# Gate and up projections of a two-layer transformer with weights stationary and x moving, on one Trainium2 core

## The chip, the cores and the metric

One core of one Trainium2 (trn2) chip. The time is device microseconds (us) of that core for one launch. Lower is better.

## The reference

A two-layer model on one sequence of 256 tokens, width 1024, fp32. It has four feed-forward stages (two per layer), a sparse-attention mixer in layer 0, a differential-attention mixer in layer 1 and a shared key/value projection between them. Each feed-forward stage is

```python
def post_norm(x, f, g, b):
    return layer_norm(DEEPNORM_ALPHA * x + f, g, b)

def swiglu(x, w_gate, w_up, w_down):
    return (jax.nn.silu(x @ w_gate) * (x @ w_up)) @ w_down

x = post_norm(x, 0.5 * swiglu(x, w_gate, w_up, w_down), g, b)
```

with w_gate and w_up of 1024 x 2816 and w_down of 2816 x 1024. Only these stages change.

## The kernel before

The 256 tokens are two tiles of 128 (tile 0 and 1, `tok` in the code). fp32 products are made of fp32r parts: a weight w is split as w_hi + w_lo, an operand x as x_hi + x_lo, and a product is x_hi w_hi + x_hi w_lo + x_lo w_hi, three matmuls into the same PSUM bank (`three`, lines 1448 to 1450).

**Weights** come in units of 1 MB (128 partitions x 2048 fp32). SyncE loads a unit into one of four slots of `raw` (line 439); ScalarE rounds it to w_hi (line 664, waits for the load and until the slot's old unit is used); VectorE subtracts to get w_lo (line 962) and frees the raw slot. TensorE waits for lo_ready of a unit and counts unit_used after its last reading. All four work through one list of units; in a feed-forward stage that starts at unit n0 it has 22 units of gate and up and 11 of down. Gate and up columns come in groups of 512: five full groups (0 to 4) of four units (gate rows 0 to 511, gate rows 512 to 1023, the same of up), then one last group of 256 columns in two units, each with 256 gate and 256 up columns of half of the rows.

**Gate and up, before** (`columns_unit`, line 1452): x is stationary, turned (features on partitions, `xt_hi`, `xt_lo`, 128 x 128 per feature tile and token tile), and 512 weight columns move. A unit takes 4 feature tiles x 3 matmuls for one token tile. TensorE runs a group for tile 0, then for tile 1, then the next group for tile 0, with acc banks 0, 1 for gate and up of tile 0 and 2, 3 for tile 1. The outcome has tokens on partitions. ScalarE takes silu of the gate bank (line 713), VectorE multiplies with 0.5 and the up bank into `h_nat` (line 1033), TensorE turns it in blocks of up to four 128 x 128 transposes into a trb bank (`turn_h`, lines 1565 and 1498), ScalarE copies that to `ht_hi` (line 717) and VectorE subtracts to `ht_lo` (line 1038). Turning the h of one tile stands in the middle of the next tile's matmuls. A feed-forward stage has 12 such blocks: ten of four transposes, two of two.

**Down** (`rows_unit`): ht_hi, ht_lo stationary, the weight rows move, in unit groups 0-2, 3-6 and 7-10, each for tile 0 (acc 0, 1), then tile 1 (acc 2, 3). The norm follows on VectorE, ScalarE and GpSimd, tile 0's beside tile 1's matmuls. The last unit of the last stage is run in two quarters of 256 columns (`last_quarters`, line 1627).

PSUM has eight banks of 512 fp32: acc 0 to 3, trb 0, 1, aux 0, 1. The order of work on each engine is written out by hand; the full groups in the middle of a stage are a hardware loop. A handful of lines elsewhere matter for the prediction: line 1821 (attention scores, 512 columns that lie in two stretches of 256), line 1729 (30-column matmuls), line 1187 (VectorE adds 120 elements read from PSUM at a step of 16 elements), lines 1128 and 1235 (reductions), and line 977 (the low part of a turned x, which TensorE waits for).

Of the kernel before, what the change touches and what calls it, by code (L numbers as in the profile page):

```python
# [26 lines left out]
P = 128  # L27
# [113 lines left out]
def count_events():  # L141
# [8 lines left out]
    for stage in STAGES:  # L150
        groups = G_FULL + 2 if stage.startswith("ffn") else 2 if stage in ("nsa_in", "kv") else 1
        for g in range(groups):
            for tok in range(TOKS):
                fill[stage, g, tok] = e
                e += 1
# [7 lines left out]
    for stage in STAGES:  # L163
        if stage.startswith("ffn"):
            for g in range(G_FULL + 1):
                turn.extend([("h", stage, g, 0), ("h", stage, g, 1)])
# [38 lines left out]
def units_through(stage, g):  # L205

    if stage.startswith("ffn"):
        in_stage = min(4 * (g + 1), UNITS_GU) if g <= G_FULL else UNITS_FFN
    else:
        in_stage = 4 * (g + 1)  # L210
# [4 lines left out]
N_UNITS = UNIT_OF["ffn3"] + UNITS_FFN  # L215

# [14 lines left out]
def build_program(nc, x_in, x_turned, const, squares_in, w_gate_up, w_downs, ln_g, ln_b, w_in, w_out_a,  # L231
                  cmp_pos, cmp_w1, cmp_b1, cmp_w2, w_kv, w_q, lambdas, subln_g, w_out_b, out):
    with ExitStack() as ctx:
# [12 lines left out]
        xt_hi = sb("xt_hi", [P, KT, SEQ], F32R)  # L246
        xt_lo = sb("xt_lo", [P, KT, SEQ], F32R)
# [85 lines left out]
        aux = ctx.enter_context(nc.psum_tensor("aux", [P, 2, 512], F32))  # L333
        score_bank = [acc[:, 0], acc[:, 1], aux[:, 0]]
# [26 lines left out]
        silu_done = sem("silu_done")  # L361
        tr_full = sem("tr_full")
# [66 lines left out]
        def _(sp):  # L429
# [11 lines left out]
            def load_ffn(stage):  # L441
# [9 lines left out]
                def group(g, peeled):  # L451
                    for j in range(4):
                        load(n0 + j, source(g, j), None if peeled else g * 4 + (n0 + j - SLOTS + 1))
# [26 lines left out]
                for half in range(2):  # L480
                    load(n0 + 4 * G_FULL + half, rows(w_gate_up[i], half * 512, 4, 2 * full, 512))
# [175 lines left out]
        def _(act):  # L657
# [50 lines left out]
            def ffn_stage(stage, pending):  # L708
                n0, e0, t0 = UNIT_OF[stage], FILL_OF[stage, 0, 0], TURN_OF["h", stage, 0, 0]
                pending()  # L710

                def silu(tok, c):
                    act.activation(sil[:, tok, 0:c], acc[:, 2 * tok, 0:c], ACT.Silu).then_inc(silu_done, 1)  # L713

                def h_high(t, bank, g, tok, k):
                    act.wait_ge(tr_full, t + 1)
                    act.activation(ht_hi[:, bass.ds(4 * g, k), tok * P:(tok + 1) * P],  # L717
                                   trb[:, bank, 0:k * P].rearrange("p (k c) -> p k c", c=P),
                                   ACT.Copy).then_inc(tr_hi, 1)

                if stage == "ffn0":
                    act.wait_ge(unit_used, n0 + 2)
                    act.wait_ge(masks_ready, 2)
                    silu(0, 512)
                    silu(1, 512)
                    split_units(n0 + 4, n0 + 8)
                    for tok in range(TOKS):
                        h_high(t0 + tok, (t0 + tok) % 2, 0, tok, 4)
                with act.Fori(1 if stage == "ffn0" else 0, G_FULL - 1) as g:
                    act.wait_ge(tile0_full, g + TILE0_FILLS[stage, 0])  # L730
                    silu(0, 512)
                    for j in range(4):
                        n = n0 + 4 + j
                        if j == 3:
                            act.wait_ge(unit_used, 4 * g + (n0 + 4))
                            silu(1, 512)
                        split_unit(n, n % SLOTS, g * 16 + 16 * (n // SLOTS + 1), g * 4 + (n - SLOTS + 1))
                    h_high(2 * g + t0, t0 % 2, g, 0, 4)
                    h_high(2 * g + (t0 + 1), (t0 + 1) % 2, g, 1, 4)
                for g in (G_FULL - 1, G_FULL):  # L740
                    c = 512 if g < G_FULL else HALF
                    filled(act, stage, g, 0)
                    silu(0, c)
                    n = n0 + 4 * (g + 1)
                    split_units(n, n + c // 128 - 1)
# [1326 lines left out]
```

## Time and profile before

| | |
|---|---|
| runs | 1024.5, 1027.33, 1029.98 us |
| median | 1027.33 us |
| profiled execution: span, first to last instruction | 1024.2 us |
| profiled execution: its own time around the span | not shown |
| mean granted TensorE clock over the span | 0.997 |
| TensorE matmul busy | 1008.7 us (98%) |
| TensorE weight load busy (beside the matmuls) | 839.5 us (82%) |
| VectorE busy | 581.7 us (57%) |
| ScalarE busy | 480.3 us (47%) |
| GpSimd busy | 108.2 us (11%) |
| moved from HBM | 177.81 MB, 175 GB/s over the span |

PE is the TensorE matmul, PEld its weight load, DVE VectorE, ACT ScalarE, POOL GpSimd, SP SyncE. The matmuls are pipelined: a matmul's duration is its latency, and the next one starts long before it has ended, so rates are read from the differences of start times. PEclk is the granted TensorE clock as a share of 2.4 GHz. The granted clock has two levels, 1.2 and 2.4 GHz. Idle time of an engine is given with what ended it. A few per cent of the matmul records can be missing.

### The profile page before, as it was taken

Reading aid. Unit: us, or ns where it says so; the run is one execution under the profiler, and the core shown is the slowest. Engines: PE = TensorE matmul, PEld = TensorE weight load, DVE = VectorE, ACT = ScalarE, POOL = GpSimd, SP = SyncE. Lnnn points to the kernel's source line nnn. Section 1 sums busy time; section 2 is a strip of 40 time slices with the busy share of each in tenths; the row PEclk is TensorE's granted clock in tenths of the full one; section 3 lists DMA queues with packets and bytes.
Section 4 is the critical chain, followed back from the end, with each engine's and each line's share of the span. In section 5 each row is a group of like instructions: output and inputs, shape, how many; then the busy total and the mean of one; then the engine's idle time right before and its main releaser. Section 6 shows DMA issues by size and latency. Waiting matters only on the chain.

```text
span 1024.2 us, 12688 instructions
## 1 busy us (share of the span) xinstructions
PE 1008.7 (98%) x4970; PEld 839.5 (82%) x4970; DVE 581.7 (57%) x585; ACT 480.3 (47%) x650; POOL 108.2 (11%) x141
## 2 busy tenths in 40 slices
PE   9999999999999999999999999999998999999997
PEld 7888888888788888888888888888887888888885
DVE  6655443765856654463575554563588774555444
ACT  7443442445673544452453434452467655554330
POOL 0010000223920100000022000000025110000000
PEclk9999999999999999999999999999999999999999
DMA  9676544650312755445447655455442364455431
GB/s 336 236 258 251 197 175 171 196 215 1 112 55 86 249 200 202 166 171 199 164 165 238 223 197 203 164 173 196 164 164 83 115 212 167 164 193 211 170 123 42
DMA packets 75836, 179.48 MB, mean 175 GB/s; under 512 B 3264, under 2 KB 5456, under 8 KB 75792
## 3 DMA queue, kind: packets, MB, share of 16 engines
q1 hardware_dynamic: 73312, 170.21, 47.5%
q0 software_dynamic: 2480, 8.66, 2.5%
q8 instruction: 31, 0.51, 0.2%
q14 instruction: 13, 0.11, 0.0%
HBM read 177.81 MB, written 1.05 MB: 175 GB/s over the span
## 4 chain that ended last, share of the span: by engine, by line
PE 94%; DVE 3%; ACT 2%; DMA 0%; issue 0%; POOL 0%; POOLq 0%; SPq 0%; DVEq 0%; ACTq 0%
PE acc L1448 27%; PE acc L1450 27%; PE acc L1449 27%; PE trb L1498 5%; PE acc L1685 2%; ACT norm_gb L775 1%; PE acc L1551 1%; PE acc L1554 1%; PE acc L1555 1%; PE acc L1821 1%; PE aux L1729 1%; DMA raw<-ffn_gate_up 0%; ACT y L795 0%; PE acc L1927 0%; DVE neg_max L1128 0%
## 5 line engine op out<-in xcount | busy, mean ns | idle before, releaser
L962 DVE TENSOR_TENSOR w_lo<-raw,w_hi 128x2048 fp32r<-128x2048 f32 x148 | 337.7, 2284 | 209.0 <-ACT w_hi L664 208.8
L664 ACT ACTIVATE w_hi<-raw 128x2048 fp32r<-128x2048 f32 x148 | 282.2, 1907 | 197.8 <-PE acc L1450 195.0
L1448 PE MATMUL acc<-w_hi,xt_hi 128*128 128x512 f32 x896 | 355.6, 397 | 0.2 <-DVE xt_lo L977 0.2
L1450 PE MATMUL acc<-w_hi,xt_lo 128*128 128x512 f32 x896 | 348.2, 389 | 0.0
L1449 PE MATMUL acc<-w_lo,xt_hi 128*128 128x512 f32 x896 | 347.6, 388 | 0.0
L1450 PEld LDWEIGHTS acc<-w_hi,xt_lo 128*128 128x128 f32 x896 | 168.1, 188 | 35.4
L1448 PEld LDWEIGHTS acc<-w_hi,xt_hi 128*128 128x128 f32 x896 | 168.4, 188 | 32.5 <-issue 1.1
L1449 PEld LDWEIGHTS acc<-w_lo,xt_hi 128*128 128x128 f32 x896 | 168.6, 188 | 31.5
L1448 PE MATMUL acc<-w_hi,ht_hi 128*128 128x512 f32 x352 | 137.4, 390 | 0.0
L1449 PE MATMUL acc<-w_lo,ht_hi 128*128 128x512 f32 x352 | 136.8, 389 | 0.0
L1450 PE MATMUL acc<-w_hi,ht_lo 128*128 128x512 f32 x352 | 136.8, 389 | 0.0
L547 POOL TENSOR_SCALAR rstd<-total 128x1 f32<-128x1 f32 x11 | 11.4, 1040 | 735.0 <-ACT aux L705 735.0
L1450 PEld LDWEIGHTS acc<-w_hi,ht_lo 128*128 128x128 f32 x352 | 66.1, 188 | 13.7
L1449 PEld LDWEIGHTS acc<-w_lo,ht_hi 128*128 128x128 f32 x352 | 66.1, 188 | 13.5
L1448 PEld LDWEIGHTS acc<-w_hi,ht_hi 128*128 128x128 f32 x352 | 66.1, 188 | 13.5
L717 ACT ACTIVATE ht_hi<-trb 128x512 f32 (+2 forms) x48 | 26.7, 556 | 106.8 <-PE trb L1498 106.8
L1038 DVE TENSOR_TENSOR ht_lo<-trb,ht_hi 128x512 f32 (+2 forms) x48 | 30.5, 642 | 70.9 <-ACT ht_hi L717 70.9
L713 ACT ACTIVATE y<-acc 128x512 f32<-128x512 f32 (+1 forms) x48 | 26.9, 563 | 70.0 <-PE acc L1450 69.7
L1033 DVE SCALAR_TENSOR_TENSOR y<-y,acc 128x512 f32<-128x512 f32 (+1 forms) x48 | 30.7, 639 | 39.6 <-ACT y L713 39.6
L705 ACT ACTIVATE aux<-y,total 128x1024 f32<-128x1024 f32 x11 | 12.3, 1120 | 53.8 <-DVE total L1014 53.8
L676 ACT ACTIVATE xt_hi<-trb 128x512 fp32r<-128x512 f32 x24 | 13.2, 596 | 40.5 <-PE trb L1498 40.5
L1498 PEld LDWEIGHTS trb<-id_r,y 128*128 128x128 f32 x200 | 24.9, 139 | 7.5 <-DVE y L993 0.6
(216 smaller groups left out, 811.2 us busy)
## 6 DMA issues: line engine op xcount, KB each, us to landing
raw<-ffn_gate_up SPq DMA_DIRECT2D x84, 1024.0 KB, 5.3
raw<-ffn_w_down SPq DMA_DIRECT2D x44, 1024.0 KB, 4.8
raw<-w_kv SPq DMA_DIRECT2D x8, 1024.0 KB, 5.1
raw<-w_in SPq DMA_DIRECT2D x6, 1024.0 KB, 5.7
raw<-ffn_gate_up SPq DMA_DIRECT2D x16, 256.0 KB, 6.3
raw<-w_out_a SPq DMA_DIRECT2D x4, 1024.0 KB, 4.8
raw<-w_q SPq DMA_DIRECT2D x4, 1024.0 KB, 5.0
raw<-w_out_b SPq DMA_DIRECT2D x4, 1024.0 KB, 5.4
```

Source lines behind the costliest of these rows:

```text
L664: act.activation(w_hi[:, slot, 0:k * c], raw[:, slot, 0:k * c], ACT.Copy).then_inc(hi_ready, 1)
L676: act.activation(dst, turned, ACT.Copy).then_inc(tr_hi, 1)
L713: act.activation(sil[:, tok, 0:c], acc[:, 2 * tok, 0:c], ACT.Silu).then_inc(silu_done, 1)
L717: act.activation(ht_hi[:, bass.ds(4 * g, k), tok * P:(tok + 1) * P], trb[:, bank, 0:k * P].rearrange("p (k c) -> p k c", c=P), ACT.Copy).t ...
L962: dve.tensor_tensor(w_lo[:, slot, 0:k * c], raw[:, slot, 0:k * c], w_hi[:, slot, 0:k * c].bitcast(F32), ALU.subtract).then_inc(lo_ready, 1)
L1033: dve.scalar_tensor_tensor(h_nat[:, tok, 0:c], sil[:, tok, 0:c], 0.5, up, ALU.mult, ALU.mult).then_inc(acc_free, 1)
L1038: dve.tensor_tensor(ht_lo[:, bass.ds(4 * g, k), tok * P:(tok + 1) * P], trb[:, bank, 0:k * P].rearrange("p (k c) -> p k c", c=P), ht_hi[:, ...
L1448: pe.matmul(out_ap, s_hi, hi, start=first, stop=False)
L1449: pe.matmul(out_ap, s_hi, lo, start=False, stop=False)
L1450: return pe.matmul(out_ap, s_lo, hi, start=False, stop=last)
L1498: ins = pe.transpose(trb[:, bank, j * P:(j + 1) * P], b, ident)
L1685: ins = pe.matmul(acc[:, 2 + m, (h % per_turn) * width:(h % per_turn + 1) * width], turned_probs[:, j % 2, k * P:(k + 1) * P], v_of(h, m, ...
```

## The change

In each feed-forward stage only group 0 is run as before. All the rest of gate and up is run with the weights stationary: a 128 x 128 block of w_hi is loaded, and 512 columns move over it, x_hi and x_lo of both token tiles (two stretches of 256); then the same block of w_lo is loaded and the 256 columns of x_hi move over it, into the first half of the same bank. xt_hi and xt_lo become one tensor for this. A bank then has 128 hidden columns on its partitions and in its free dimension the x_hi half (256 tokens) and the x_lo half. VectorE adds the two halves with a tensor_reduce, two banks (1024 fp32 in, 512 out) per instruction: the gates to `sil`, where ScalarE takes silu in place, the ups to `h_nat`, where VectorE multiplies. The result is already turned: ScalarE copies it from SBUF to ht_hi, VectorE subtracts to ht_lo, without a transpose. The group of 256 columns moves from the end to right behind group 0, on SyncE too. Its gates use aux 0, 1 and its ups acc 0, 1; full groups use trb 0, 1 and acc 0, 1 for gates and aux 0, 1 and acc 2, 3 for ups. The numbers of semaphore counts, turns and fills follow.

The core of the diff:

```diff
-        xt_hi = sb("xt_hi", [P, KT, SEQ], F32R)
-        xt_lo = sb("xt_lo", [P, KT, SEQ], F32R)
+        xt = sb("xt", [P, 2, KT, SEQ], F32R)
+        xt_hi, xt_lo = xt[:, 0], xt[:, 1]
...
+        half_gate, half_up = [aux[:]], [acc[:, 0:2]]
+        full_gate, full_up = [trb[:], acc[:, 0:2]], [aux[:], acc[:, 2:4]]
```

SyncE, the order of the loads:

```diff
                     group(0, True)
+                for half in range(2):
+                    load(n0 + 4 + half, rows(w_gate_up[i], half * 512, 4, 2 * full, 512))
                 with sp.Fori(1, G_FULL) as g:
                     group(g, False)
                 if stage == "ffn0":
                     for tok in range(TOKS):
                         load_x(tok)
-                for half in range(2):
-                    load(n0 + 4 * G_FULL + half, rows(w_gate_up[i], half * 512, 4, 2 * full, 512))
```

ScalarE:

```diff
+                split_units(n0 + 8, n0 + 9)
+                wide_silus(1, s0 + 1)
+                wide_high(1, s0 + 1, 4 * G_FULL)
+                split_units(n0 + 9, n0 + 10)
+                with act.Fori(1, G_FULL) as g:
                     for j in range(4):
+                        n = n0 + 6 + j
+                        if j == 1:
+                            wide_silus(2, 2 * g + s0)
                         if j == 3:
+                            wide_high(2, 2 * g + s0, 4 * g)
                         split_unit(n, n % SLOTS, g * 16 + 16 * (n // SLOTS + 1), g * 4 + (n - SLOTS + 1))
```

VectorE:

```diff
+                def summed(to, pairs, done):
+                    for part, banks in enumerate(pairs):
+                        dve.tensor_reduce(to[:, part].rearrange("p (b s) -> p b s", s=SEQ),
+                                          banks.rearrange("p b (a s) -> p b s a", a=2), AX.X, ALU.add).then_inc(done, 1)
+
+                def wide_gates(pairs, used):
+                    dve.wait_ge(unit_used, used)
+                    summed(sil, pairs, gate_summed)
+
+                def wide_products(pairs, used, count):
+                    dve.wait_ge(unit_used, used)
+                    summed(h_nat, pairs, up_summed)
+                    for part in range(len(pairs)):
+                        dve.wait_ge(wide_silu, count + part)
+                        dve.wait_ge(up_summed, count + part)
+                        dve.scalar_tensor_tensor(h_nat[:, part], sil[:, part], 0.5, h_nat[:, part], ALU.mult,
+                                                 ALU.mult).then_inc(wide_gated, 1)
...
+                split_units(n0 + 8, n0 + 9)
+                wide_gates(half_gate, n0 + 6)
+                wide_products(half_up, n0 + 6, s0 + 1)
+                wide_low(1, s0 + 1, 4 * G_FULL)
+                split_units(n0 + 9, n0 + 10)
+                with dve.Fori(1, G_FULL) as g:
                     for j in range(4):
+                        n = n0 + 6 + j
+                        if j == 1:
+                            wide_gates(full_gate, 4 * g + (n0 + 4))
                         if j == 3:
+                            wide_products(full_up, 4 * g + (n0 + 6), 2 * g + s0)
+                            wide_low(2, 2 * g + s0, 4 * g)
                         split_unit(n, n % SLOTS, 4 * g + (n + 1))
```

TensorE:

```diff
+            def wide_unit(n, half, banks):
+                hi, lo = weights(w_hi, n), weights(w_lo, n)
+                for b, bank in enumerate(banks):
+                    cols = slice(b * P, (b + 1) * P)
+                    for k in range(4):
+                        kt = 4 * half + k
+                        pe.matmul(bank.rearrange("p (a s) -> p a s", a=2), hi[:, k, cols], xt[:, :, kt, :],
+                                  start=(kt == 0), stop=False)
+                        ins = pe.matmul(bank[:, 0:SEQ], lo[:, k, cols], xt_hi[:, kt, :], start=False, stop=(kt == KT - 1))
+                ins.then_inc(unit_used, 1)
...
+                    group(1, e0 + 1, n0, range(4), columns_unit, {3: lambda: turn_h(0)})
+                for half in range(2):
+                    if half == 1:
+                        if stage == "ffn0":
+                            turn_h(0)
+                        turn_h(1)
+                    pe.wait_ge(lo_ready, n0 + 4 + half + 1)
+                    wide_unit(n0 + 4 + half, half, [aux[:, 0], aux[:, 1], acc[:, 0], acc[:, 1]])
+                for tok in range(TOKS):
+                    copied("h", stage, tok)
+                with pe.Fori(1, G_FULL) as g:
+                    for j in range(4):
+                        n = n0 + 2 + j
+                        if j == 0:
+                            pe.wait_ge(up_summed, s0 + 1)
+                            pe.wait_ge(gate_summed, 2 * g + (s0 - 1))
+                        if j == 2:
+                            pe.wait_ge(up_summed, 2 * g + (s0 - 1))
+                        pe.wait_ge(lo_ready, 4 * g + (n + 1))
+                        wide_unit(n, j % 2, [bank[:, b] for bank in (full_gate, full_up)[j // 2] for b in range(2)])
```

Down waits for gate_summed of the last group (tile 0's banks), up_summed of the last group (tile 1's) and wide_done 3, 7 and 9 of the stage ahead of its three unit groups.

## Rows read from the trace of the kernel before

**Rows 1.** Part 1 of the page (busy), and part 2's row of the clock.

```profile
PE 1008.7 (98%) x4970; PEld 839.5 (82%) x4970; DVE 581.7 (57%) x585; ACT 480.3 (47%) x650; POOL 108.2 (11%) x141
...
PEclk9999999999999999999999999999999999999999
```

**Rows 2.** Part 4 of the page, the chain that ended last, by line.

```profile
PE acc L1448 27%; PE acc L1450 27%; PE acc L1449 27%; PE trb L1498 5%; PE acc L1685 2%; ACT norm_gb L775 1%; PE acc L1551 1%; PE acc L1554 1%; PE acc L1555 1%; PE acc L1821 1%; PE aux L1729 1%; DMA raw<-ffn_gate_up 0%; ACT y L795 0%; PE acc L1927 0%; DVE neg_max L1128 0%
```

**Rows 3.** Windows: busy time in the second feed-forward stage, with clock and DMA share.

```profile
340.00:515.00 175.00, 175.00 (x801) 144.44 (x800) 89.42 (x65) 79.41 (x65) 1.89 (x4) 1.00 0.53 186
```

**Rows 4.** Timeline of PE in ffn0, full groups: start, duration, line, tiles.

```profile
36.71 0.60 PE L1498 MATMUL trb<-id_r,y 128*128 128x128 f32 x4
...
37.07 0.48 PE L1448 MATMUL acc<-w_hi,xt_hi 128*128 128x512 f32 x1
...
37.61 0.40 PE L1450 MATMUL acc<-w_hi,xt_lo 128*128 128x512 f32 x1
...
38.30 0.39 PE L1450 MATMUL acc<-w_hi,xt_lo 128*128 128x512 f32 x1
...
47.82 0.39 PE L1450 MATMUL acc<-w_hi,xt_lo 128*128 128x512 f32 x1
```

**Rows 5.** Timeline of PE in ffn0, a block of two transposes.

```profile
128.03 0.38 PE L1498 MATMUL trb<-id_r,y 128*128 128x128 f32 x2
...
129.41 0.39 PE L1450 MATMUL acc<-w_hi,xt_lo 128*128 128x512 f32 x1
```

**Rows 6.** Timeline of PE, last unit of the kernel, 256 columns, first and last of twelve.

```profile
1015.26 0.28 PE L1448 MATMUL acc<-w_hi,ht_hi 128*128 128x256 f32 x1
...
1016.57 0.28 PE L1450 MATMUL aux<-w_hi,ht_lo 128*128 128x256 f32 x1
```

**Rows 7.** Timeline of PE in the first mixer, lines 1821 and 1729.

```profile
275.86 0.71 PE L1821 MATMUL aux<-nks,nqs 128*128 128x512 f32 x2
276.41 0.29 PE L1825 MATMUL aux<-diag_bf,id_bf 128*128 128x256 bf16 x1
...
220.15 0.97 PE L1729 MATMUL aux<-blk,norm_gb 128*128 128x30 f32 x8
```

**Rows 8.** Timeline of ffn1: the last matmul of tile 0, its reader.

```profile
343.07 0.40 PE L1450 MATMUL acc<-w_hi,xt_lo 128*128 128x512 f32 x1
...
343.51 0.60 ACT L713 ACTIVATE y<-acc 128x512 f32<-128x512 f32 x1
```

**Rows 9.** Timeline of nsa_in: TensorE behind VectorE.

```profile
201.29 1.29 DVE L977 TENSOR_TENSOR xt_lo<-trb,xt_hi 128x512 fp32r<-128x512 f32 x2 [2.20 <-ACT xt_hi L676]
...
202.13 0.47 PE L1448 MATMUL acc<-w_hi,xt_hi 128*128 128x512 f32 x1 [0.23 <-DVE xt_lo L977]
```

**Rows 10.** Groups of instructions of DVE by form: busy us, mean ns, idle before.

```profile
L962 DVE TENSOR_TENSOR w_lo<-raw,w_hi 128x2048 fp32r<-128x2048 f32 x146 | 334.9, 2296 | 208.9 <-ACT w_hi L664 208.8
...
L1128 DVE TENSOR_REDUCE neg_max<-aux 128x2 f32<-128x512 f32 x12 | 8.2, 686 | 3.1 <-PE aux L1825 2.9 <-PE aux L1666 0.2
...
L1187 DVE TENSOR_TENSOR blk<-trb,pos_sb 64x120 f32<-64x120 f32 x16 | 3.8, 276 | 0.1
...
L1235 DVE TENSOR_REDUCE cmax<-cs 128x16 f32<-128x256 f32 x2 | 0.8, 420 | 0.1
```

**Rows 11.** Timeline of ACT in ffn1, the split of unit n0+6.

```profile
351.76 1.92 ACT L664 ACTIVATE w_hi<-raw 128x2048 fp32r<-128x2048 f32 x1 [0.81 <-PE acc L1450]
```

**Rows 12.** Part 6 of the page, DMA issues: KB each, us to landing.

```profile
raw<-ffn_gate_up SPq DMA_DIRECT2D x84, 1024.0 KB, 5.3
```

**Rows 13.** Timeline of PE around its longest idle time.

```profile
268.09 0.28 PE L1825 MATMUL acc<-diag_bf,id_bf 128*128 128x256 bf16 x1
270.59 0.76 PE L1498 MATMUL trb<-id_r,norm_gb 128*128 128x128 f32 x4 [2.22 <-DVE pct L1243]
```

**Rows 14.** Windows: the 3.4 us behind that idle time, clock before the DMA share.

```profile
271.00:274.40 3.40, 3.40 (x17) 3.05 (x14) 0.64 (x2) 2.90 (x10) 3.32 (x4) 0.50 0.90 295
```

**Rows 15.** Groups of instructions of PEld by form.

```profile
L1448 PEld LDWEIGHTS acc<-w_hi,xt_hi 128*128 128x128 f32 x896 | 168.4, 188 | 32.5 <-issue 1.1
```

More of the change, by code:

```diff
@@ L150, in count_events @@
     for stage in STAGES:
-        groups = G_FULL + 2 if stage.startswith("ffn") else 2 if stage in ("nsa_in", "kv") else 1
-        for g in range(groups):
+        groups = ("first", "down") if stage.startswith("ffn") else range(2) if stage in ("nsa_in", "kv") else range(1)
+        for g in groups:
             for tok in range(TOKS):
@@ L164, in count_events @@
         if stage.startswith("ffn"):
-            for g in range(G_FULL + 1):
-                turn.extend([("h", stage, g, 0), ("h", stage, g, 1)])
+            pair("h", stage)
         if stage == "nsa_in":
@@ L361, in build_program @@
         silu_done = sem("silu_done")
+        gate_summed = sem("gate_summed")
+        wide_silu = sem("wide_silu")
+        up_summed = sem("up_summed")
+        wide_gated = sem("wide_gated")
+        wide_hi = sem("wide_hi")
+        wide_done = sem("wide_done")
         tr_full = sem("tr_full")
@@ L723, in ffn_stage @@
                     act.wait_ge(masks_ready, 2)
-                    silu(0, 512)
-                    silu(1, 512)
+                    silu(0)
+                    silu(1)
                     split_units(n0 + 4, n0 + 8)
[L727 to L731, printed above, removed]
+                else:
+                    filled(act, stage, "first", 0)
+                    silu(0)
+                    split_units(n0 + 4, n0 + 7)
+                    filled(act, stage, "first", 1)
+                    silu(1)
+                    split_units(n0 + 7, n0 + 8)
@@ L1003, in norm @@
                 k = NORM_OF[stage]
-                group = G_FULL + 1 if stage.startswith("ffn") else 0
+                group = "down" if stage.startswith("ffn") else 0
                 e = FILL_OF[stage, group, tok]
@@ L1054, in ffn_stage @@
-                with dve.Fori(1 if stage == "ffn0" else 0, G_FULL - 1) as g:
-                    gated(2 * g + i0, 0, 512)
+                    filled(dve, stage, "first", 1)
+                    gated(1)
+                    split_units(n0 + 6, n0 + 8)
+                else:
+                    gated(0)
+                    split_units(n0 + 4, n0 + 7)
+                    gated(1)
+                    split_units(n0 + 7, n0 + 8)
+                for tok in range(TOKS):
+                    at = slice(0, 4), slice(tok * P, (tok + 1) * P)
+                    low_part(("h", stage, tok), ht_hi[:, at[0], at[1]], ht_lo[:, at[0], at[1]])
```

146 lines of the change are left out of this document (44 added, 102 removed).

## The prediction, made before the changed kernel was seen to run

> **What bounds the kernel now.** I read the page first. TensorE is busy 98% of the span, VectorE half of it, and the granted clock is at its upper level, 2.4 GHz, in all 40 slices [rows 1]. The chain that ended last names TensorE lines almost alone: the three matmul lines 1448 to 1450 hold 81%, the transposes of line 1498 another 5%, VectorE and DMA next to nothing [rows 2]. The stretches say the same of the stages that change: in the whole second feed-forward stage TensorE has no idle time, VectorE is busy 89 us of 175 and ScalarE 79 [rows 3]. So in these stages the time is the sum of TensorE's issue steps, and the change can win only by fewer or shorter steps. It can lose by longer steps or by a wait, and any wait is new.
>
> A matmul's shown duration (0.39 us) is latency; what counts is the step between starts. In steady state 42 steps of 512-column matmuls take 47.82 - 38.30 = 9.52 us, 0.2267 us each [rows 4].
>
> **Removed: transposes of h.** A feed-forward stage has ten blocks of four transposes and two of two (22 tiles of hidden columns, 2 token tiles); after it, two blocks of four. A block of four starts at 36.71 and the sixth matmul behind it at 38.30; without the block it would be at 36.71 + 5 x 0.2267 = 37.84, so a block costs 0.46 us, the slower matmuls behind it included [rows 4]. A block of two: 129.41 - 128.03 - 5 x 0.2267 = 0.25 us, and there are two of these in a stage [rows 5]. Per stage 8 x 0.463 + 2 x 0.25 = 4.2 us, in four stages **-16.8 us**. All of it is on the path, since TensorE never waits there.
>
> **Changed: the shape of the matmuls.** For a 128 x 128 block of weights before: 6/4 = 1.5 matmuls of 512 columns. After: one of 512 (both parts of x of both tiles) and one of 256. The columns are the same, 768; the instructions go from 1.5 to 2. The last unit of the kernel has twelve matmuls of 256 columns, each with its own weight load: 11 steps take 1016.57 - 1015.26 = 1.31 us, 0.119 us each [rows 6]. A pair is 0.2267 + 0.1191 = 0.3458 us against 1.5 x 0.2267 = 0.3400: 5.8 ns more. A stage has (2 + 16) units x 16 = 288 pairs: 4 x 288 x 5.8 ns = **+6.6 us** (5.5 to 7.7 for 1 ns of rounding either way). The Trainium skill, TensorE: Matmul & The Clock Gate, section "Wait — 56ns, not 53.3ns?", gives a fixed cost of about 2.5 ns per warm matmul. With that the extra half matmul would cost 1.25 ns and this term 1.4 us; the rows disagree, they show 13 ns over the column time (227 against 213, 119 against 107), and the row decides.
>
> The moving operand now lies in two stretches of 256 columns. The nearest row is line 1821, which reads two stretches too: its two matmuls behind a block of transposes take 276.41 - 275.86 = 0.55 us, where two plain ones take 37.61 - 37.07 = 0.54 [rows 4, 7]. I cost it at nothing.
>
> **Added: one bare wait per stage.** The half group (units n0+4, n0+5) fills aux and acc 0, 1 at once, and group 1 needs acc 0, 1 for its gates. TensorE waits at its first unit for gate_summed and up_summed of the half. Behind that wait stands everything TensorE has, then ScalarE's splits that want used units, then SP's loads. Steps: the last matmul ends 0.28 us after its start [rows 6]; its reader starts 0.04 us later (343.07 + 0.40 to 343.51) [rows 8]; two sums on VectorE; TensorE starts 0.15 us after a VectorE result (201.29, of two in 1.29 us the first ends at 201.98; matmul at 202.13) [rows 9]. A sum reads 1024 fp32 of PSUM and writes 512. No row has that; reductions take 686 ns for 512 inputs and 420 for 256, 1.04 ns per input, so 1.22 us [rows 10]. Two in a row overlap by 0.09 us, as two of about 0.69 do that take 1.29 together [rows 9]: 2.35 us. The next matmul starts 0.28 + 0.04 + 2.35 + 0.15 = 2.82 us after the last instead of 0.12: 2.70 us, in four stages **+10.8 us**. Bounds: a little under that (2.1 us of sums, +9.8) and twice the time per input (+19.4), see the rivals. It needs VectorE free. Carried forward in the second feed-forward stage from ScalarE's split of unit n0+6 at 351.76 [rows 11]: group 0 ends at 343.3 (a step after the matmul at 343.07 [rows 8]) + 48 x 0.2267 + 0.46 = 354.7, the silu of tile 1 and the split of n0+7 at 357.3, the second copy of turned h at 361.4, the split of n0+8 at 363.3 and VectorE's part of it at 365.6; the half group ends at 354.7 + 2 x 5.53 + 0.46 = 366.2. In ffn0 the margin is some 0.4 us. A later VectorE adds just what it is late.
>
> **Hidden.** In a full group TensorE needs 64 pairs, 22.1 us; VectorE 4 splits x 2.30 + 4 sums x 1.22 + 4 short ones x 0.69 = 16.8 us [rows 10]. The sums of gates have the 11 us of the ups before anyone needs the banks, those of ups the next gates; the last split ends some 9 us after the group's end and is wanted 16.5 us after it. If sums doubled, VectorE would need 21.1 us, and all cover would be gone but 1.0 us. ScalarE's copies and silus are as many elements as before. The four loads of a group have 22 us and take 5.3 each to land [rows 12]; the half units only trade places with group 1, and units are now wanted every 5.5 us instead of every 2.7, so ffn0's start gets easier. Down opens on acc 0, 1, free since the last gates; its second tile comes 8.2 us later, when the last up sums are over. The GpSimd queue is not touched.
>
> **The clock.** TensorE is idle 2.5 us in each of the four waits. The one such gap before (end of 268.09 to 270.59, 2.22 us) is followed by 3.4 us at 0.50 of the clock, 1.2 GHz [rows 13, 14]. That stretch of dense matmuls would here lose half of 3.4, 1.7 us. The work around the old gap was thin, around the new ones it is dense, so I can't say that each falls: I take two of four, **+3.4 us**, bounds 0 and 6.8. [...]
>
> **Sum.** -16.8 + 6.6 + 10.8 + 3.4 = +4.0 us. The span is 1024.2; what that execution took around its span isn't shown, and the runs were 1024.5, 1027.33 and 1029.98, so the span lies 0.3 under the fastest and 3.1 under the median. I add the difference to the median: **1031.3 us**. About 0.5%, 5.1 us, is what this kernel's measurement can tell from no change.
>
> **Rivals.**
> - *A, the clock never falls:* +0.6, 1027.9. For it: the dense work on both sides. *A4, it falls all four times:* +7.4, 1034.7.
> - *B, slower: the sums are slow.* Place: the wait for the half's two sums. Their innermost step is 256 elements, 1 KB. Price, if each input costs double: a sum takes 2.29 us, two more 2.14 us per stage, +8.6; with two clock falls +12.6, and four (the gap is then 4.7 us) +16.0, 1043.3. It decides (slower by over 5.1 us) from 1.36 us per sum with two falls. Against it: line 1187 adds 120 elements that it reads from PSUM at a step of 16 elements in 276 ns, about what 1.04 ns each plus the 0.15 of the other rows gives [rows 10]. But its step is shorter, and no row reduces pairs. The Trainium skill, SBUF — State Buffer, section "Door 1: The DMA port swizzle", gives PSUM lines of 8 bytes and a penalty for patterns that are not contiguous; it says so of matmuls, and row 1187 shows none on VectorE.
> - *C, faster:* the 256-column matmul beside a 512 costs just half of one, and no clock falls: -16.8 + 10.8 = -6.0, 1021.3. For it: the twelve of rows 6 stand among their like only; against it, that their overhead is that of a 512.
> - *D, the weight load shows:* it takes 188 ns in the mean [rows 15] against a step of 119. If it set the step: 69 ns x 1152 = +79 us. Against it: the twelve with a load each at 119, and 30-column matmuls with loads of line 1729, eight in 0.97 us with the latency of the last, about 0.10 each [rows 7].
>
> **Chances.** The forecast (one to three falls) 0.45, A 0.15, A4 0.12, B 0.12, C 0.12, D 0.04. In the forecast one or two falls (+2.3, +4.0) are within 5.1 us, three (+5.7) beyond: 0.32 and 0.13. So faster 0.12 (C), same 0.15 + 0.32 = 0.47, slower 0.13 + 0.12 + 0.12 + 0.04 = 0.41. The range reaches from C, 1021, over A, the forecast and A4 with the sums' lower part up to 1038; B and D, 0.16, are left out.
>
> **What would show it.** Right: no L1498 rows of h but eight per stage; pairs of starts 0.346 us apart; four idle spells of TensorE of 2.5 us, each before the first matmul of group 1 and put down to the VectorE sum, and none elsewhere in these stages; perhaps stretches at 0.50 right behind them; sums at 1.22 us. Wrong: a sum far from 1.2 us, a step of the 256s away from 0.12, idle time of TensorE in the loop (VectorE or ScalarE late), or gaps ended by a split instead of a sum.

## The result and the profile after

The changed kernel takes 1037.58 us in the median of four runs (1034.21 to 1041.68); the kernel before, run beside it, 1025.95 (1024.5 to 1029.98). The ratio is **1.0117, interval 1.0093 to 1.014**: slower by 9.5 to 14.4 us. I had forecast +4.0 us, no change that can be told; what came is a clear loss. 1037.58 is at the very top of my range.

The profiled execution is the longest of the four: 1041.68 us, span 1039.8, 15.6 us over the span before. Its page, the parts on busy time and the granted clock, and the chain that ended last by line:

```profile
PE 1013.6 (97%) x5402; PEld 861.1 (83%) x5402; DVE 664.9 (64%) x649; ACT 471.8 (45%) x636; POOL 108.4 (10%) x141
...
PEclk9999999999899999999999999999999999999999
...
PE acc L1471 14%; PE acc L1473 14%; PE acc L1472 14%; PE acc L1569 13%; PE aux L1569 7%; PE acc L1571 7%; PE trb L1569 6%; PE trb L1521 4%; PE aux L1571 4%; PE trb L1571 3%; PE acc L1716 2%; DVE y L1044 1%; ACT norm_gb L784 1%; PE acc L1587 1%; PE acc L1590 1%; PE acc L1591 1%
```

Against [rows 1, 2]: TensorE has 432 instructions more (576 matmuls more, 144 transposes less) and is still the chain; VectorE went from 57% to 64% and appears in the chain with 1%, its sums of line 1044. The old three matmul lines are now 1471 to 1473 (down and the mixers), the new units 1569 (512 columns) and 1571 (256). One slice of the clock, in the first mixer, is not at its upper level.

The list of TensorE's waits, first two rows (in total, times, longest):

```profile
PE trb L1569 <- DVE y L1044: 10.5, 4, 2.6
PE trb L1521 <- DVE pct L1266: 2.2, 1, 2.2
```

The second row is the old gap in the mixer [rows 13]. The first is new, and there is nothing else new: four waits of 2.6 us, one in each feed-forward stage. One of them on the timeline, TensorE and then VectorE:

```profile
39.88 0.28 PE L1571 MATMUL acc<-xt,w_lo 128*128 128x256 f32 x1
42.79 0.79 PE L1569 MATMUL trb<-xt,w_hi 128*128 128x512 f32 x1 [2.63 <-DVE y L1044]
```

```profile
40.20 1.22 DVE L1044 TENSOR_REDUCE y<-aux 128x512 f32<-128x1024 f32 x1 [0.78 <-PE acc L1571]
41.34 1.21 DVE L1044 TENSOR_REDUCE y<-acc 128x512 f32<-128x1024 f32 x1
```

From start to start 2.91 us instead of 0.12: 2.79 lost. VectorE was free when the last matmul ended, so the two sums alone make the wait. Two of the three groups of sums by form (busy us, mean ns), beside the splits of the weights:

```profile
L971 DVE TENSOR_TENSOR w_lo<-raw,w_hi 128x2048 fp32r<-128x2048 f32 x146 | 333.8, 2295 | 188.9 <-ACT w_hi L675 188.8
L1044 DVE TENSOR_REDUCE y<-acc 128x512 f32<-128x1024 f32 x36 | 43.7, 1214 | 0.0
L1044 DVE TENSOR_REDUCE y<-aux 128x512 f32<-128x1024 f32 x20 | 24.5, 1224 | 25.7 <-PE acc L1571 25.7
```

1.21 to 1.22 us, as worked out from [rows 10]; the splits take what they took there.

**The clock.** Windows: first, third, fourth and fifth row here are the 3.4 us behind the waits of ffn0, ffn1, ffn2 and ffn3, the second is a stretch of the first mixer. The third number from the end is the granted clock.

```profile
42.80:46.20 3.40, 3.40 (x11) 2.92 (x12) 1.60 (x3) 2.43 (x2) 0.00 (x0) 0.50 0.41 153
...
274.90:285.20 10.30, 10.30 (x43) 8.59 (x42) 6.49 (x10) 6.23 (x21) 9.67 (x11) 0.50 0.53 164
...
377.30:380.70 3.40, 3.40 (x13) 2.92 (x12) 2.22 (x2) 1.84 (x2) 0.00 (x0) 0.50 0.01 5
610.40:613.80 3.40, 3.40 (x19) 2.96 (x20) 1.59 (x3) 2.44 (x2) 0.00 (x0) 1.00 0.31 122
...
882.50:885.90 3.40, 3.40 (x12) 2.83 (x11) 1.67 (x2) 2.39 (x2) 0.00 (x0) 0.50 0.13 51
```

Three of the four waits are followed by 3.4 us at 0.50, that is at 1.2 GHz: 11 to 13 matmuls where ffn2, whose clock stayed up, has 19. I call such a stretch a fall. What one costs is read from the first unit of group 1, from its first matmul to that of the next unit: in ffn0, with a fall, and in ffn2, without.

```profile
43.59 0.63 PE L1569 MATMUL trb<-xt,w_hi 128*128 128x512 f32 x1
...
44.23 0.63 PE L1569 MATMUL trb<-xt,w_hi 128*128 128x512 f32 x1
...
50.07 0.40 PE L1569 MATMUL trb<-xt,w_hi 128*128 128x512 f32 x1
...
610.31 0.50 PE L1569 MATMUL trb<-xt,w_hi 128*128 128x512 f32 x1 [2.62 <-DVE y L1044]
...
616.06 0.40 PE L1569 MATMUL trb<-xt,w_hi 128*128 128x512 f32 x1
```

50.07 - 42.79 = 7.28 us against 616.06 - 610.31 = 5.75: a fall costs 1.5 us. It is less than half of 3.4 because a pair (one matmul of 512 columns and one of 256) takes 44.23 - 43.59 = 0.64 us at half the clock, less than twice what it takes at the full one (next paragraph). And the mixer, which the change does not touch, is at 0.50 for 10.3 us, where it was for 3.4 [rows 14].

**The step of a pair.** A pair is followed from start to start. Line 1569 in ffn0 and in ffn3, each time a matmul and the one 16 pairs later:

```profile
61.03 0.40 PE L1569 MATMUL acc<-xt,w_hi 128*128 128x512 f32 x1
...
66.68 0.40 PE L1569 MATMUL acc<-xt,w_hi 128*128 128x512 f32 x1
...
900.17 0.39 PE L1569 MATMUL aux<-xt,w_hi 128*128 128x512 f32 x1
...
905.72 0.39 PE L1569 MATMUL trb<-xt,w_hi 128*128 128x512 f32 x1
```

5.65 / 16 = 0.353 us and 5.55 / 16 = 0.347. The mean over each stage, from all its starts, the half group's with them, is 0.3531, 0.3532, 0.3532 and 0.3473. I had 0.3458.

**Where the 15.6 us lie.** The first transposes of x behind ffn1, in the kernel before and in the changed one, are landmarks that both have:

```profile
511.94 1.09 PE L1498 MATMUL trb<-id_r,x 128*128 128x128 f32 x8
```

```profile
522.66 1.09 PE L1521 MATMUL trb<-id_r,x 128*128 128x128 f32 x8
```

There the changed kernel is 10.7 us late. Differences of such landmarks give what each stage adds in each of the twelve other profiles, against the kernel before (the experiments follow below):

| kernel | ffn0 | first mixer | ffn1 | ffn2 | ffn3 |
|---|---|---|---|---|---|
| changed | +3.7 | +3.2 | +3.8 | +2.4 | +2.2 |
| changed, again | +3.8 | +3.3 | +2.1 | +3.8 | +0.6 |
| x in one stretch | +3.8 | -1.6 | +2.1 | +2.3 | +2.3 |
| no wait | -0.9 | 0.0 | -0.7 | -0.5 | -0.6 |
| wait filled with matmuls | +0.5 | -1.6 | +0.6 | +0.7 | +2.3 |
| no wait, by fours | -1.9 | -1.6 | -1.4 | -1.3 | -1.3 |
| wait, by fours | +3.0 | 0.0 | +1.3 | +1.4 | +3.1 |
| no wait, by sixteens | -2.4 | 0.0 | -1.9 | -1.8 | -1.9 |
| no wait, by fours, again | -1.8 | -1.6 | -1.4 | -1.2 | -1.3 |
| no wait, by fours, one stretch | -1.2 | +0.1 | -1.4 | -1.2 | -1.3 |
| no wait, one stretch | -0.7 | -1.6 | -0.6 | -0.5 | -0.6 |
| before, h turned twice | +4.3 | +3.3 | +4.9 | +4.6 | +4.9 |

The key/value projection is in the column of ffn2. What the second mixer adds or takes, at most 0.4 us in a profile, is left out of the table.

### The profile page after: what moved, and what is told of

Its sections match the earlier page's. It is cut to its first block, busy times and chain, and to the rows that moved or that the text cites. A ratio compares the mean times of both kernels' runs of the same rounds, so it can differ in the third digit from the quotient of the medians.

```text
span 1039.8 us, 13588 instructions
## 1 busy us (share of the span) xinstructions
PE 1013.6 (97%) x5402; PEld 861.1 (83%) x5402; DVE 664.9 (64%) x649; ACT 471.8 (45%) x636; POOL 108.4 (10%) x141
## 4 chain that ended last, share of the span: by engine, by line
PE 93%; DVE 3%; ACT 2%; issue 0%; DMA 0%; POOL 0%; POOLq 0%; SPq 0%; DVEq 0%; ACTq 0%
PE acc L1471 14%; PE acc L1473 14%; PE acc L1472 14%; PE acc L1569 13%; PE aux L1569 7%; PE acc L1571 7%; PE trb L1569 6%; PE trb L1521 4%; PE aux L1571 4%; PE trb L1571 3%; PE acc L1716 2%; DVE y L1044 1%; ACT norm_gb L784 1%; PE acc L1587 1%; PE acc L1590 1%; PE acc L1591 1%
## 5 line engine op out<-in xcount | busy, mean ns | idle before, releaser
L1569 PE MATMUL acc<-xt,w_hi 128*128 128x512 f32 x576 | 206.0, 397 | 0.0
L1571 PE MATMUL acc<-xt,w_lo 128*128 128x256 f32 x576 | 161.7, 281 | 0.0
L1569 PEld LDWEIGHTS acc<-xt,w_hi 128*128 128x128 f32 x576 | 108.3, 188 | 26.3
L1471 PE MATMUL acc<-w_hi,xt 128*128 128x512 f32 (+1 forms) x320 | 127.3, 398 | 0.2 <-DVE xt L986 0.2
L1473 PE MATMUL acc<-w_hi,xt 128*128 128x512 f32 (+1 forms) x320 | 123.5, 386 | 0.0
L1472 PE MATMUL acc<-w_lo,xt 128*128 128x512 f32 (+1 forms) x320 | 123.4, 386 | 0.0
L1569 PE MATMUL aux<-xt,w_hi 128*128 128x512 f32 x320 | 114.6, 398 | 0.0
L1571 PEld LDWEIGHTS acc<-xt,w_lo 128*128 128x128 f32 x576 | 109.0, 189 | 0.0
L1569 PE MATMUL trb<-xt,w_hi 128*128 128x512 f32 x256 | 96.1, 412 | 10.5 <-DVE y L1044 10.5
L1571 PE MATMUL aux<-xt,w_lo 128*128 128x256 f32 x320 | 89.8, 281 | 0.0
L1571 PE MATMUL trb<-xt,w_lo 128*128 128x256 f32 x256 | 73.9, 289 | 0.0
L1569 PEld LDWEIGHTS aux<-xt,w_hi 128*128 128x128 f32 x320 | 60.1, 188 | 14.3
```

The source lines that it names most:

```text
L1471: pe.matmul(out_ap, s_hi, hi, start=first, stop=False)
L1472: pe.matmul(out_ap, s_hi, lo, start=False, stop=False)
L1473: return pe.matmul(out_ap, s_lo, hi, start=False, stop=last)
L1569: pe.matmul(bank.rearrange("p (a s) -> p a s", a=2), hi[:, k, cols], xt[:, :, kt, :], start=(kt == 0), stop=False)
L1571: ins = pe.matmul(bank[:, 0:SEQ], lo[:, k, cols], xt_hi[:, kt, :], start=False, stop=(kt == KT - 1))
```

## The experiments

Theories after the result: the waits are the larger part of the loss, by their 2.8 us each and the clock that falls behind them; and the pair is too long, either because its moving operand lies in two stretches, or because matmuls of two lengths alternate.

### The change once more

No edit.

> The changed kernel once more, unaltered. Theory: four waits of 2.6 us of idle TensorE at fixed places, three or four of them followed by 3.4 us at half clock, and pair steps of 0.353 us in most feed-forward stages; the time again 1034 to 1042 us. If pair steps of 0.347 us (seen in the last stage only) are a matter of the execution and not of the stage, they will stand in other stages this time, each with 1.9 us less. Rival: the slow pairs belong to the stages 0 to 2 by what ScalarE, VectorE and the loads do there; then the same stages are slow again.

1036.86 us (1033.65 to 1039.44), ratio 1.009 (1.0065 to 1.0116). The same four waits, and again three are followed by 3.4 us at 0.50, this time in ffn0, ffn1 and ffn2. The pair is 0.3531, 0.3475, 0.3529, 0.3473: a stage may have either step, so neither the stage's weights nor its place chooses it. The loss of the first measurement stands.

### Both parts of x in one stretch

```diff
-        xt = sb("xt", [P, 2, KT, SEQ], F32R)
-        xt_hi, xt_lo = xt[:, 0], xt[:, 1]
+        xt = sb("xt", [P, KT, 2, SEQ], F32R)
+        xt_hi, xt_lo = xt[:, :, 0], xt[:, :, 1]
...
-                        pe.matmul(bank.rearrange("p (a s) -> p a s", a=2), hi[:, k, cols], xt[:, :, kt, :],
+                        pe.matmul(bank, hi[:, k, cols], xt[:, kt].rearrange("p a s -> p (a s)"),
```

> x_hi and x_lo of a feature tile lie side by side, so the moving operand of the 512-column matmul is one stretch of 512 instead of two of 256; nothing else is changed. Theory A (two stretches cost): pair steps fall from 0.353 to 0.346 us everywhere, 1152 x 6.6 ns = 7.6 us less than the changed kernel, about 1030. Rival B (the slow step comes from the alternation of 512 and 256 columns): steps stay 0.353 in most stages and the time stays within 2 us of the changed kernel.

1035.37 us (1034.81 to 1035.87), ratio 1.0087 (1.0068 to 1.0107), within the interval of the changed kernel. Pairs 0.3532, 0.3474, 0.3475, 0.3532: the same two steps with one stretch of 512 columns. Two stretches cost nothing, as costed; the length of a pair has another cause.

### The wait taken away

The half group sums its ups in acc 2, 3 instead of acc 0, 1. Group 1's ups come to these banks 11 us after its gates have begun, so its first unit needs nothing of the half group; each group's last wait moves to the end of the loop. The half group now waits for its third bank to be free of tile 1's group 0 (`acc_free`).

```diff
-        half_gate, half_up = [aux[:]], [acc[:, 0:2]]
+        half_gate, half_up = [aux[:]], [acc[:, 2:4]]
...
+                    if b == 2 and third is not None:
+                        pe.wait_ge(acc_free, third)
...
-                    wide_unit(n0 + 4 + half, half, [aux[:, 0], aux[:, 1], acc[:, 0], acc[:, 1]])
+                    wide_unit(n0 + 4 + half, half, [aux[:, 0], aux[:, 1], acc[:, 2], acc[:, 3]],
+                              e0 + 2 if half == 0 else None)
...
-                        if j == 0:
-                            pe.wait_ge(up_summed, s0 + 1)
-                            pe.wait_ge(gate_summed, 2 * g + (s0 - 1))
...
+                    pe.wait_ge(gate_summed, 2 * g + (s0 + 1))
```

> The half group uses aux 0, 1 and acc 2, 3 instead of aux 0, 1 and acc 0, 1, so group 1 needs none of its banks for the gates and TensorE doesn't wait for the half's sums; nothing is left out. Theory: the four idle spells vanish (2.8 us each, 11.2 in all) and with them the half-clock stretches behind them (about 1.5 us each, 3 or 4 of them): 16 to 17 us less than the changed kernel, about 1021, faster than the kernel before by some 4 us. Rival (the time goes elsewhere, VectorE is the limit behind the wait): idle spells of about the same sum appear at a later unit, and the time falls by under 5 us.

**1022.52 us** (1020.38 to 1023.33), ratio **0.9951** (0.9932 to 0.9969). TensorE's list of waits now begins with the old gap, and no row of it is of a feed-forward stage's units:

```profile
PE trb L1521 <- DVE pct L1266: 2.2, 1, 2.2
PE trb L1521 <- ACT y L797: 1.3, 3, 0.6
PE aux L1727 <- DVE diag_bf L1168: 1.1, 1, 1.1
```

No feed-forward stage has a stretch at 0.50 before its last matmul. So the wait, with the clock behind it, costs 1036.86 - 1022.52 = 14.3 us, more than the whole loss. But without the wait my terms give -16.8 + 6.6 = -10.2, and -3.9 came (the four stages of the profile: -2.7). The timeline, 16 pairs again:

```profile
61.05 0.40 PE L1571 MATMUL acc<-xt,w_hi 128*128 128x512 f32 x1
...
66.70 0.40 PE L1571 MATMUL acc<-xt,w_hi 128*128 128x512 f32 x1
```

0.353 us, and so in all four stages (0.3533). With that the terms are -16.8 + 1152 x 0.0133 = -1.5; the four stages lie 1.2 us below that, so the transposes that are gone may have been worth 18.0 us rather than 16.8, which no run separates. The longer step is thus not something that the wait brings.

### The wait filled with matmuls

Eleven matmuls of 512 columns into bank trb 0 stand ahead of the wait; group 1 overwrites what they leave there. Nothing is left out.

```diff
+                for _ in range(11):
+                    pe.matmul(trb[:, 0].rearrange("p (a s) -> p a s", a=2), xt_hi[:, 0, 0:P], xt[:, :, 0, :],
+                              start=True, stop=True)
                 with pe.Fori(1, G_FULL) as g:
```

> The wait stays; ahead of it TensorE runs eleven 512-column matmuls (2.5 us) into trb 0, whose content is thrown away when group 1 starts that bank anew. No part of the result is left out. Theory (the clock falls because TensorE idles): group 1 starts as late as before, but no stretch at half clock follows; 3 or 4 stretches x 1.5 us = 4.5 to 6 us less than the changed kernel, about 1032. Rival (the fall has another cause, such as the sums on VectorE or power): half-clock stretches stay at the same places and the time is the same or up to 1 us more.

1028.55 us (1026.43 to 1033.44, ten runs), ratio 1.003 (1.0013 to 1.0047). The timeline at the wait, and the window behind it:

```profile
39.99 0.28 PE L1571 MATMUL acc<-xt,w_lo 128*128 128x256 f32 x1
40.11 2.66 PE L1621 MATMUL trb<-xt 128*128 128x512 f32 x11
42.91 0.49 PE L1569 MATMUL trb<-xt,w_hi 128*128 128x512 f32 x1
```

```profile
43.00:46.40 3.40, 3.40 (x20) 2.97 (x21) 1.59 (x3) 2.44 (x2) 0.00 (x0) 1.00 0.36 137
```

Group 1 starts 42.91 - 39.99 = 2.92 us after the half group's last matmul, as with the bare wait (2.91): the sums still set it. But the clock stays at 1.00, here and behind the three others; the kernel is 8.3 us faster for 44 matmuls more. So it is TensorE's idleness, not the wait or the work behind it, that lets the clock fall. The 8.3 us are more than the falls can give (three of 1.5 us). This rests on four waits of one profile; at the rate of the idle waits in this study, 11 falls in 16, four in a row without one would be a chance of 1 in 100. In this profile the mixer kept its clock too (-1.6 us), which the edit does not explain, and three stages have the shorter pair. With that pair in both, ffn1 went from +2.1 (the changed kernel, again) to +0.6, the 1.5 us of a fall; in ffn0, from +3.8 to +0.5, the shorter pair has its part. The pairs are 0.3473, 0.3473, 0.3470 and 0.3533: the two steps occur where no clock falls as well.

### Grouped by fours, without and with the wait

In each bank the four matmuls of 512 columns come first, then the four of 256. Once on the kernel without the wait, once on the changed kernel.

```diff
                                   start=(kt == 0), stop=False)
+                    for k in range(4):
+                        kt = 4 * half + k
                         ins = pe.matmul(bank[:, 0:SEQ], lo[:, k, cols], xt_hi[:, kt, :], start=False, stop=(kt == KT - 1))
```

> As the version without the wait (half group in aux and acc 2, 3), and in each bank the four 512-column matmuls (w_hi) come first, then the four of 256 columns (w_lo), instead of in turn. The same work, the same result. Without the wait the pairs stood at 0.3533 us in all four stages. Theory (the slow step comes from the alternation of 512 and 256 columns): steps of 0.227 after a 512 and 0.119 after a 256 with one small extra per change of length, a mean pair of about 0.346, 1152 x 7 ns = 8 us less, about 1014. Rival (the slow step is a matter of how TensorE resumes after waits, whatever the order): the mean pair stays at 0.353 in most stages, and the time within 2 us of 1022.

> The changed kernel with its wait, only the order in each bank altered: four matmuls of 512 columns, then four of 256. Theory (alternation): mean pair 0.346 in all stages; against 0.353 in two or three stages of the changed kernel, 4 to 6 us less, about 1031, and the same four waits and half-clock stretches. Rival: no change, 1034 to 1041, with slow pairs in some stages.

Without the wait 1019.59 us (1018.31 to 1023.77), ratio 0.9952 (0.9934 to 0.997); measured once more 1019.4, 0.9938 (below). The forecast of 1014 was missed, and by this ratio the order gives nothing over the version without the wait (0.9951, beside another median of the kernel before); by stages it does, -5.9 against -2.7. With the wait 1033.24 us (1031.28 to 1036.47), ratio 1.0077 (1.0049 to 1.0104): the same four waits, two of them followed by 3.4 us at 0.50. The timeline without the wait:

```profile
99.83 1.09 PE L1571 MATMUL acc<-xt,w_hi 128*128 128x512 f32 x4
100.76 0.64 PE L1575 MATMUL acc<-xt,w_lo 128*128 128x256 f32 x4
101.23 1.09 PE L1571 MATMUL aux<-xt,w_hi 128*128 128x512 f32 x4
102.17 0.63 PE L1575 MATMUL aux<-xt,w_lo 128*128 128x256 f32 x4
102.64 1.09 PE L1571 MATMUL aux<-xt,w_hi 128*128 128x512 f32 x4
```

Eight pairs in 102.64 - 99.83 = 2.81 us, 0.351 each where 0.346 had been expected, and this in all four stages (0.3502 to 0.3514 in the kernel with the wait). Four of 512 take 100.76 - 99.83 = 0.93 us where four steps of [rows 4] are 0.907; four of 256 take 101.23 - 100.76 = 0.47, 0.118 each, about as in [rows 6]. In the one profile by fours with a wait the two steps of alternation are gone, and the 512s carry what is too much: some 23 ns for each change up, shared by four pairs.

### The kernel before, h turned twice

To measure the term that the change removes: the transposes of h issued twice, 176 more.

```diff
-            def turn_blocks(t, bank, blocks, wait):
+            def turn_blocks(t, bank, blocks, wait, times=1):
...
-                for j, b in enumerate(blocks):
-                    ins = pe.transpose(trb[:, bank, j * P:(j + 1) * P], b, ident)
+                for _ in range(times):
+                    for j, b in enumerate(blocks):
+                        ins = pe.transpose(trb[:, bank, j * P:(j + 1) * P], b, ident)
...
-                                g + (t0 + tok) // 2)
+                                g + (t0 + tok) // 2, 2)
```

> The kernel before, each block of transposes of h run twice into the same bank (same result): 40 blocks of four and 8 of two, 176 more transposes. Theory (a transpose is on TensorE's path at 0.109 us a piece, the rest of the 0.46 us of a block of four is what changing over costs): 176 x 0.109 = 19.2 us more than before, about 1045.5. Rival (part of the blocks is hidden, so that removing them gave less than 16.8 us): under 12 us more.

1045.33 us (1043.08 to 1048.01), ratio 1.0189 (1.0165 to 1.0212), +20.8 us on the median beside it. The block of eight on the timeline:

```profile
36.81 1.03 PE L1499 MATMUL trb<-id_r,y 128*128 128x128 f32 x8
37.60 0.48 PE L1448 MATMUL acc<-w_hi,xt_hi 128*128 128x512 f32 x1
```

0.79 us to the next matmul, against 0.36 for a block of four [rows 4]: 0.108 us per transpose, all on the path. By stages the profile has 4.3 to 4.9 us, 18.7 in all, for 44 transposes each; 3.3 more come from the mixer, which again was at half clock for 10.2 us in a stage without an edit.

### Grouped and in one stretch; no wait and in one stretch

The edits above put together: the grouped kernel without the wait with the other layout of xt, and the kernel without the wait with it.

> Without the wait, 512-column matmuls grouped, and x_hi and x_lo of a feature tile side by side: one stretch of 512 columns. In the grouped version with two stretches a 512 behind a 512 stood at 233.5 ns, in the kernel before (512 weight columns in one stretch) at 226.7. Theory (two stretches cost 6.8 ns where 512s follow each other; alternation hides this under its own extra): that step falls to 226.7, the mean pair from 0.3509 to about 0.346 us, 1152 x 5 ns = 5 to 6 us less than the grouped version, about 1014. Rival (the 233.5 ns belong to the stationary weights or to the bank written, not to the stretches): steps and time as in the grouped version, 1019.6 within 1.5.

> Without the wait, matmuls of 512 and 256 columns in turn, one stretch. Theory (alternation has its own slow step of 0.353 us a pair or, in some stages, 0.347, whatever the stretches): within 2 us of the version without the wait in two stretches (1022.5), slow pairs in most stages. Rival (stretches matter here too once no wait is in the way): pairs at 0.346 in all stages and about 1015.

1020.71 us (1018.72 to 1021.21), 0.9943 (0.9929 to 0.9957), and 1022.34 us (1020.44 to 1025.65), 0.9965 (0.9951 to 0.9978). Both have the pairs of their counterparts in two stretches, 0.3509 and 0.3535. The layout is out for the second time, here with no wait beside it.

### By sixteens, and the fours again

All 16 matmuls of 512 columns of a unit first, over its four banks, then all 16 of 256.

```diff
+                for b, bank in enumerate(banks):
+                    cols = slice(b * P, (b + 1) * P)
                     for k in range(4):
```

> Without the wait; per unit first all sixteen 512-column matmuls of its four banks, then all sixteen of 256 columns. In the grouped version (four and four) the four 512 steps are 235, 234, 236, 224 ns against 226.7 in long runs before, the 256 steps 118 to 120. Theory (every change of length leaves an extra of some 24 ns, spread over the next few steps): here one change each way per unit, pair 0.3475 us at most against 0.3509, 1152 x 3.5 ns = 4 us less than the grouped version, about 1015.5. Rival (233.5 ns is the step of a 512-column matmul with a w_hi block stationary, in whatever run): steps stay 233 through the run of sixteen, time 1019.6 within 1.

> The grouped version (four and four, no wait) again on the same chip as the long runs, as its yardstick: pairs at 0.351 us, 5 us under the kernel before.

**1018.5 us** (1016.84 to 1020.1), ratio **0.9923** (0.9908 to 0.9939); the fours again 1019.4 us (1018.62 to 1022.48), 0.9938 (0.9922 to 0.9955). This is the best version found; it beats both kernels. Its interval overlaps that of the fours, and of the 4 us expected over them only 0.9 came; the stages of the two profiles give -8.0 against -5.7, and the mixer, with 3.4 us at half clock here and none there, takes 1.6 back. The steps tell the two apart. One unit by sixteens:

```profile
95.46 2.00 PE L1571 MATMUL aux<-xt,w_hi 128*128 128x512 f32 x8
97.30 1.98 PE L1571 MATMUL acc<-xt,w_hi 128*128 128x512 f32 x8
99.11 1.12 PE L1577 MATMUL aux<-xt,w_lo 128*128 128x256 f32 x8
100.07 1.12 PE L1577 MATMUL acc<-xt,w_lo 128*128 128x256 f32 x8
101.03 2.00 PE L1571 MATMUL aux<-xt,w_hi 128*128 128x512 f32 x8
```

The first eight of 512 take 97.30 - 95.46 = 1.84 us, the second eight 1.81, which is 8 x 0.2267; the 256s take 0.96 per eight, 0.120 each. So behind the change from 256 to 512 columns some 26 ns are lost over the next few matmuls, and then nothing more; the change down to 256 costs nothing. A pair is 5.57 / 16 = 0.348: sixteen pairs share the loss of one change. The steps that it settles at, 0.2267 and 0.120, add up to 0.3467, and that is the shorter step of alternation (5.55 / 16 in ffn3): one by one, the changes of length cost nothing in that pattern and 6.6 ns a pair in the longer one. What else changes with the length is not the cause as far as the runs show: w_hi and w_lo alternate in the kernel before at 0.2267, and the layout is out. That the 256s write only half a bank was not tried.

## Why the prediction went wrong, point by point

**The frame was right.** TensorE's sum of steps sets these stages, and the only new wait is the one named. Terms by stage: -4.2 (transposes) + 2.79 (wait) + 288 x (0.3532 - 0.3400) = 3.80 (pairs) gives +2.4 for a stage without a fall; ffn2 shows +2.4. With the 1.5 us of a fall it is +3.9; ffn1 shows +3.8. In the kernel by sixteens a stage should give -4.2 + 288 x 0.0080 = -1.9; it shows -1.8 to -2.4.

| term | forecast | in the profiled execution |
|---|---|---|
| transposes of h | -16.8 | -16.8 fits; 0.108 us each measured |
| pairs | +6.6 | 288 x (3 x 0.0132 + 0.0073) = +13.5 |
| two stretches | 0 | 0 |
| waits | +10.8 | 4 x 2.79 = +11.2 |
| clock behind the waits | +3.4 | 3 falls of 1.5, +4.5 |
| clock in the first mixer | not in the sum | +3.2 |
| sum | +4.0 | +15.6; the span shows +15.6 |

**The step that failed** is the pair, "0.2267 + 0.1191 = 0.3458 us": I added two steps, each measured among matmuls of its own length, and took rounding for their bounds. Where the two alternate, a pair takes 0.353 us in three of this profile's stages and 0.347 in one. I had read the same kind of cost in [rows 4], where the matmuls behind a block of transposes come at 0.27 us instead of 0.2267, and charged it to the transposes without asking whether a change of length alone brings it. The runs by fours and sixteens show that it does. The upper bound of 7.7 us for this term is what the shorter pair would give in all stages (1152 x 0.0067); it was about 6 too low for what came, since alternation was a state that no row showed, and I bounded it by rounding instead. With this term alone put right the forecast would have been +10.9, clearly slower.

The Trainium skill, TensorE: Matmul & The Clock Gate, section "Wait — 56ns, not 53.3ns?", has a fixed cost of about 2.5 ns per warm matmul. The trace disagrees: over the column time (213 + 107 = 320 ns), where two such costs would be 5 ns, the pair has 33 ns in one pattern, 27 in the other and 28 by sixteens.

**The clock.** I took two falls of four. Over the four profiles that keep the idle wait (the changed kernel twice, one stretch, the fours), 11 of 16 waits were followed by one: three, three, three and two. In the first unit of group 1 each costs 1.4 to 1.6 us (against stages without a fall and with the same pair), not the 1.7 that half of 3.4 us would be. The Trainium skill, the same page, section "What's actually happening", has the clock at half after enough idleness and at full rate after enough work. 2.6 us of idle time were enough here in 11 of 16 waits; and in the four waits that were filled with matmuls the clock kept its level, as that page has it. What I left out is the old gap in the mixer: I took its 3.4 us as fixed. It went to 10.3 here, for +3.2 us.

**The sums** were right to 0.01 us, and with them rival B fell: the groups are at 1214 and 1224 ns, and no wait on VectorE came in these stages but the four. The 2.79 us against 2.70 lie behind the second sum: it ends at 42.55, and TensorE starts 0.24 us later, not 0.15 as in [rows 9].

**The rivals.** A and A4 (none or four falls) did not come, three did, with +5.7 in my own numbers; the true figure lay above it by the pairs and the mixer. C needed a pair of 0.340 us; none is shorter than 0.3467. D fell: the loads still take 0.19 us, and the 256s pass at 0.12. "Nothing else waits" held too.

**The trade itself.** Without the wait, the change gives 0.5%; without it and with one change of length per unit, 0.8% (the intervals of the two overlap). So the idea that matmuls of 512 and 256 columns replace 1.5 of 512 and the transposes is sound, and the choice of banks for the half group cost more than it gained.

## What to carry to other kernels

A wait of TensorE costs its length and, in most cases here, 1.5 us more of clock behind it; look first whether another assignment of banks removes it, and fill it with matmuls whose outcome nobody reads if none does. When a change mixes matmuls of different lengths, take the step from a row that has the same mixture; if no row has it, its range is what the nearest disturbed rows show (here those behind the transposes), not the rounding of two undisturbed ones. Then keep equal lengths together.

## What was not expected of the hardware

- Where equal lengths are grouped, 23 to 26 ns are lost over the next four to eight matmuls behind a change from 256 to 512 columns, and none that shows at the change down. Why is open.
- Where the lengths alternate one by one, there are two patterns, 0.353 and 0.347 us a pair. From the second unit of group 1 to the end a stage holds one; the half group ahead of the wait can have the other, as in ffn3 of the first profile. The same kernel has another distribution in its next execution. In the four profiles with a wait of any kind (the changed kernel twice, one stretch, filled) 8 of 16 stages have the longer one; in the two without a wait all 8 have it. Between all short and all long lie 4 x 288 x 0.006 = 6.9 us. The changes of pattern that the traces show lie behind a wait or a block of transposes, so such an interruption may choose it; what decides is open. That grouping leaves one pattern rests on one profile with the wait, four stages from 0.3502 to 0.3514; the four grouped profiles without a wait say little, since alternation has one pattern there too.
- The first mixer's gap of 2.2 us, which no edit touched, was followed by no half clock in five of the profiles, by 3.4 us in five (the kernel before among them) and by 10.2 to 10.3 us in three. From none to 3.4 is 1.6 us of time, from 3.4 to 10.2 is 3.3. This is a good part of the spread of single runs: the kernel before ran from a span of 1022.4 us at a mean clock of 0.999 to 1028.1 at 0.992. Both profiles of the changed kernel have the 10.2 us, but so has the kernel before with h turned twice, and the same change in one stretch has none; I take it for no effect of the change, which these few profiles do not settle.
- Summing two halves of a bank from PSUM, 1024 inputs whose innermost step is 1 KB, runs at the rate of a plain reduction: 1214 and 1224 ns.
